# The first eight recurrent projections from the scaled input alone, with the projected shift added afterwards

### Which function is being tuned?

```python
mod = silu(c) @ w_ada + b_ada          # shift1, scale1, gate1, shift2, scale2, gate2
h = rmsnorm(x, g_norm1) * (1 + scale1) + shift1
z = h @ w_in                            # conf_v, conf_g, rnn_x, rnn_gate, mg_a, mg_b
u = conf_v * sigmoid(conf_g)            # causal depthwise conv of width 31, LayerNorm, silu, @ w_conf_out
xr = causal_dwconv(rnn_x, w_rnn_conv)   # width 4, then gates r and i and the scan
y_b = (scan(a, bx) * gelu(rnn_gate)) @ w_rnn_out
x = x + gate1 * ((sigmoid(mg_a) * y_a + sigmoid(mg_b) * y_b) @ w_out)
# then RMSNorm, scale2 and shift2, w_up, conv of width 3, gelu(gate) * value, w_down, final RMSNorm
```

### What does the change do?

- The scale slabs (`w_ada` 8 to 15) load into a buffer of their own, `WX`, which lies where `UP` will be. The weight ring starts with the eight slabs of `rx` 0 to 7, and the shift slabs (`w_ada` 0 to 7) load into `WX` after that.
- On the two prompt tiles ScalarE first makes `H = X * scale`. TensorE projects it with eight slabs, and ScalarE keeps the results in float32 in `RXF`.
- When the shift is there, TensorE multiplies the eight slabs by it (17 columns each), and ScalarE writes `RX = RXF + BET`. `H` is then made again with the shift, by VectorE for the first tile and by ScalarE for the second. The sample tile is projected from the full `H`.
- The first tile's part of `RXF` lies over `HG`, the second tile's in `XM`, which overlaps `YA` in the layout; the evictions of `hg` and `mgb` in the first pass wait for the shifted copies of it.
- The output semaphores `y_out` become 8 where they were 24.

```diff
+    WX = alloc("WX", [128, 8, 8 * 128], BF16)          # over UP
+    RXF = [alloc("RXF", [128, NEARLY, 512], F32), XM]  # over HG
...
             rms("n1", 0, pass_tiles(0)[0])
             for k in range(8):
-                adaln(8 + k)
-                adaln(k)
+                adaln_early(8 + k)
...
+                        def early_tile(js, ct):
+                            bs = [bank(rx_a, "early", j, ct.idx) for j in js]
+                            for k in range(8):
+                                w.wait_ge(*h_a.at("scaled", ct.idx, k))
+                                for j, b in zip(js, bs):
+                                    ins = e.matmul(PSB[b][:, 0:512], lhsT=got[j][0][:, k, :], rhs=hr(k, ct), start=(k == 0), stop=(k == 7))
...
+                        for j in range(NEARLY):
+                            got.append(slab(("w_in", 16 + j), 8))
+                            early_tile((j,), tiles[0])
...
+                        early_tile((0, 1, 2, 3), tiles[1])
+                        rms("n1", 0, tiles[2])
+                        for k in range(4):
+                            adaln_early(k)
+                        for j in range(4, NEARLY):
+                            early_tile((j,), tiles[1])
+                            for k in {4: (4, 5), 5: (6,), 6: (7,)}.get(j, ()):
+                                adaln_early(k)
+                        b = bank(beta_a)
+                        counts.bank["beta"] = b
+                        w.wait_ge(*shb_v.at())
+                        for j in range(NEARLY):
+                            for k in range(8):
+                                ins = e.matmul(PSB[b][:, 17 * j:17 * j + 17], lhsT=got[j][0][:, k, :], rhs=SHB[:, k, :], start=(k == 0), stop=(k == 7))
+                        ins.then_inc(*mm.up("beta"))
+                        for j in range(NEARLY):
+                            rx_tile("rx", j, *got[j], tiles[2], rx_a)
+                        proj("hg", (p, 0), ("w_in", 26), 8, hr, h1_ready, tiles, gelu_a)
...
+            def shifted(j, ct):
+                e.activation(out=ct.halo_w(RX, j, 3), in_=RXF[ct.idx][:, j, :], func=AF.Identity, bias=BET[:, j, 16:17], scale=1.0).then_inc(*rx_a.up("rx", 0, j, ct.idx))
...
+                        for j in range(5):
+                            early_out(j, tiles[0])
+                            squares("n1", 0, tiles[1], 2 * j, min(2 * j + 2, 8))
+                        rms("n1", 0, tiles[1], 8)
+                        for ch in range(8):
+                            if ch < 3:
+                                early_out(5 + ch, tiles[0])
+                            scaled(tiles[1], ch)
+                        rms("n1", 0, tiles[2])
+                        for j in range(NEARLY):
+                            early_out(j, tiles[1])
+                            for k in {4: (4, 5), 5: (6,), 6: (7,), 7: ()}.get(j, (j,)):
+                                adaln(k)
+                        w.wait_ge(*mm.at("beta"))
+                        e.activation(out=BET, in_=PSB[counts.bank.get("beta", 0)][:, 0:136].rearrange("p (k t) -> p k t", t=17), func=AF.Copy).then_inc(*beta_a.up())
+                        for k in range(8):
+                            modulate("n1", 0, tiles[1], k)
+                            rx_out(k, tiles[2])
...
+                        for j in (0, 1):
+                            for ct in tiles[:2]:
+                                shifted(j, ct)
...
+            w.wait_ge(*mm.at("early", NEARLY - 1, 0))
+            for ch in range(8):
+                ct = pass_tiles(0)[0]
+                e.tensor_scalar(out=ct.flat2(H, ch), in0=ct.flat2(X, ch), scalar1=modp(ct, 1, ch), scalar2=modp(ct, 0, ch),
+                                op0=ALU.mult, op1=ALU.add).then_inc(*h_v.up("n1", 0, 0, ch))
...
+            for fc in range(8, 16):
+                e.dma_start(out=WX[:, fc % 8, :], in_=dram["w_ada"][fc]).then_inc(*early_in[fc % 8].up(fc))
             feed(1)
+            for fc in range(8):
+                w.wait_ge(*mm.at("ada", 8 + fc))
+                e.dma_start(out=WX[:, fc, :], in_=dram["w_ada"][fc]).then_inc(*early_in[fc].up(fc))
...
-                                w.wait_ge(*slab_in[17 % NWB].at(17))
+                                w.wait_ge(*early_in[5].at(13))
```

More of the change, by code:

```diff
@@ L33 @@
 NREST = 4
+NEARLY = 8
 DOWNS = ((0, 0), (0, 2), (1, 1), (1, 1), (1, 1), (0, 0), (0, 0), (0, 0))
@@ L66 @@
 KLIST = gate_klist()
+ORDER = ("r0 k0 k1 k2 k3 m0 r1 r2 p0 r3 G0 u0 k4 u1 r4 v0 X0 G1 u2 v1 k5 S0 k6 X1 r5 k7 v2 r6 G2 u3 r7 X2 d0 d1 G3 "
[3 rows of a table added]
 class Counts:
@@ L192, in build @@
     off[0] = gt_at
+    SHB = alloc("SHB", [128, 8, 17], BF16)
+    off[0] = gt_at
     FS = alloc("FS", [128, 48, NS, 2], F32)
@@ L196, in build @@
     CTs = GT[1][:, 0:136].rearrange("p (k t) -> p k t", t=17)
+    BET = GT[2][:, 0:136].rearrange("p (k t) -> p k t", t=17)
     FX = alloc("FX", [128, 16], F32)
@@ L202, in build @@
     UP = alloc("UP", [128, 32, NB + NPH + 10 * NS], BF16)
+    up_end = off[0]
+    off[0] = region
+    WX = alloc("WX", [128, 8, 8 * 128], BF16)
+    off[0] = up_end
     US = alloc("US", [128, 2, 4, NPH + 2 * NS], BF16)
@@ L209, in build @@
     RX = alloc("RX", [128, 10, 3 + TP + NS * 11], BF16)
+    hg_at = off[0]
     HG = alloc("HG", [128, 10, NCMAX], BF16)
+    off[0] = hg_at
+    RXF = [alloc("RXF", [128, NEARLY, 512], F32), XM]
     off[0] = early
@@ L272, in build @@
         u_in = [sig("u_in%d" % i, 16) for i in range(8)]
+        early_in = [sig("early_in%d" % i, 16) for i in range(8)]
         s_in = [sig("s_in%d" % i, 16) for i in range(8)]
@@ L276, in build @@
         cso_out, csn_out, st_out = sig("cso_out", 16), sig("csn_out", 16), sig("st_out", 16)
-        y_out = [[sig("y_out%d_%d" % (t, i), 16) for i in range(8)] for t in range(3)]
+        y_out = [sig("y_out%d" % i, 16) for i in range(8)]
         mm, sqmm = sig("mm"), sig("sqmm")
@@ L288, in build @@
         norm_v, h_a = sig("norm_v"), sig("h_a")
+        shb_v, beta_a = sig("shb_v"), sig("beta_a")
         csn_p, mgb_a, old_a, uh_a = sig("csn_p"), sig("mgb_a"), sig("old_a"), sig("uh_a")
@@ L304, in h_done @@
         def h_done(since, p, ti, ch):
-            return h_v.at(since, p, 2, 7) if ti == 2 else h_a.at(since, p, ti, ch)
+            if ti == 2:
+                return h_v.at(since, p, 2, 7)
+            if (since, p, ti) == ("n1", 0, 0):
+                return h_v.at("n1", 0, 0, ch)
+            return h_a.at(since, p, ti, ch)
         def ffn_plan():
@@ L345, in mix_plan @@
         def mix_plan():
-            order = ("r0 k0 k1 k2 k3 m0 r1 r2 p0 r3 G0 u0 k4 u1 r4 v0 X0 G1 u2 v1 k5 S0 k6 X1 r5 k7 v2 r6 G2 u3 "
[4 rows of a table removed]
+            order = ORDER
             names = {"r": "rx", "k": "conv4", "v": "vg", "u": "u", "G": "gates", "X": "scan", "m": "mgb", "L": "lnstat",
@@ L445, in adaln, with adaln_early @@
                 mm.also("slab", m)
+            def adaln_early(fc):
+                b = bank(mod_a, fc)
+                counts.bank[("ada", fc)] = b
+                w.wait_ge(*const_v.at("ctb"))
+                w.wait_ge(*early_in[fc % 8].at(fc))
+                for k in range(8):
+                    ins = e.matmul(PSB[b][:, 0:17], lhsT=WX[:, fc % 8, 128 * k:128 * k + 128], rhs=CTb[:, k, :], start=(k == 0), stop=(k == 7))
+                ins.then_inc(*mm.up("ada", fc))
             def rms_open(since, p, ct):
@@ L559, in pe_program @@
                     if what == "rx" and i == 0 and p == 0:
-                        first = (("rx", 0, 16, rx_a), ("hg", 0, 26, gelu_a), ("rx", 1, 17, rx_a), ("hg", 1, 27, gelu_a), ("mgb", 0, 44, mgb_a))
                         got = []
[L562 to L570, removed]
+                        def early_tile(js, ct):
[4 more added lines that the diff above has]
+                                    ins = e.matmul(PSB[b][:, 0:512], lhsT=got[j][0][:, k, :], rhs=hr(k, ct), start=(k == 0), stop=(k == 7))
+                                    if k == 7:
+                                        counts.bank[("early", j, ct.idx)] = b
+                                        ins.then_inc(*mm.up("early", j, ct.idx))
@@ new lines, in pe_program @@
+                        for j in range(NEARLY):
+                            got.append(slab(("w_in", 16 + j), 8))
+                            early_tile((j,), tiles[0])
+                            if j == 3:
+                                bq = rms_open("n1", 0, tiles[1])
+                            for ch in {3: range(5), 5: range(5, 8)}.get(j, ()):
+                                rms_ch(bq, tiles[1], ch)
+                            if j == 5:
+                                rms_close(bq, "n1", 0, tiles[1])
@@ L583, in pe_program @@
                                         rms_close(bq, "nf", p - 1, old)
-                    elif what == "rx" and i >= 2:
-                        proj("rx", (p, i), ("w_in", 16 + i), 8, hr, h1_ready, tiles, rx_a)
```

(86 more changed lines are left out.)

### What does the profiler show before the change?

The page is one execution under the profiler, slowest core; times in us unless marked ns, Lnnn a source line. Parts: engine busy times, 40 slices in busy tenths (PEclk is TensorE's granted clock), DMA queues, the critical chain, the costliest instruction groups (busy, mean ns, idle before and its releaser), DMA issues.

```text
span 1349.2 us, 27074 instructions; the slowest of 8 cores (1342.5 to 1349.2 us)
## 1 busy us (share of the span) xinstructions
PE 1268.6 (94%) x8620; PEld 633.6 (47%) x8620; DVE 985.1 (73%) x1381; ACT 836.9 (62%) x1431; POOL 367.5 (27%) x769
## 2 busy tenths in 40 slices
PE   2599999999999989999999999999999999999996
PEld 1245555555554445455554444455544444444442
DVE  1268796666585789979668777878767569968685
ACT  4558577776402868568576676878850387656463
POOL 3132122113311146436232322211021123425230
PEclk9989999999999989999999999999999999999998
DMA  9869566547989434564333766545378544645543
GB/s 182 163 79 133 79 84 94 84 81 108 189 173 208 91 65 70 80 128 71 62 62 45 165 144 99 78 79 82 56 137 174 94 77 63 96 77 78 79 79 125
DMA packets 111208, 138.78 MB, mean 103 GB/s; under 512 B 27472, under 2 KB 56160, under 8 KB 111072
## 3 DMA queue, kind: packets, MB, share of 16 engines
q0 software_dynamic: 66752, 99.81, 49.4%
q1 hardware_dynamic: 44320, 37.24, 9.8%
HBM read 213.88 MB, written 12.32 MB: 168 GB/s over the span
## 4 chain that ended last, share of the span: by engine, by line
PE 84%; DVE 5%; ACT 4%; issue 3%; DMA 3%; POOL 0%; DVEq 0%; ACTq 0%; POOLq 0%
PE psb L433 38%; PE psb L687 23%; PE psb L489 7%; PE psb L667 5%; PE psb L611 3%; DMA WB<-w_ada 3%; PE psb L628 2%; PE psb L554 2%; PE psb L458 2%; DVE TB L1292 1%; ACT H L768 1%; DVE TB L1294 1%; DVE X L1100 1%; PE psb L443 0%; ACT UPB L961 0%
## 5 line engine op out<-in xcount | busy, mean ns | idle before, releaser
L687 PE MATMUL psb<-H,WB 128*128 128x512 bf16 (+1 forms) x1920 | 362.0, 348 | 9.0 <-ACT TB L969 5.6
L433 PE MATMUL psb<-H,WB 128*128 128x512 bf16 (+1 forms) x1896 | 359.8, 349 | 1.0 <-ACT X L941 0.5
L687 PEld LDWEIGHTS psb<-H,WB 128*128 128x128 bf16 x1920 | 173.1, 98 | 193.6 <-issue 15.6
L433 PEld LDWEIGHTS psb<-H,WB 128*128 128x128 bf16 x1896 | 170.3, 98 | 182.9 <-issue 7.6
L961 ACT ACTIVATE UPB<-psb 128x512 bf16<-128x512 f32 (+1 forms) x240 | 130.5, 544 | 114.7 <-PE psb L687 111.2
L1292 DVE SCALAR_TENSOR_TENSOR TB<-UPB,PV,TB 128x1024 f32<-128x1024 bf16 (+2 forms) x160 | 142.9, 893 | 60.8 <-ACT TB L969 57.8
L969 ACT ACTIVATE TB<-psb,PV 128x512 f32<-128x512 f32 (+1 forms) x240 | 174.6, 730 | 1.1 <-DVE GV L1307 1.0
L1294 DVE SCALAR_TENSOR_TENSOR TB<-UPB,PV,TB 128x1024 f32<-128x1024 bf16 (+2 forms) x160 | 144.0, 900 | 16.7
L1389 POOL DMA_DIRECT2D WB<-w_in x104 | 56.1, 540 | 256.7 <-PE psb L433 122.0
L1095 DVE SCALAR_TENSOR_TENSOR X<-psb,MOD,X 128x512 f32<-128x512 f32 x128 | 91.9, 747 | 43.9 <-PE psb L489 42.8
L433 PE MATMUL psb<-GV,WB 128*128 128x512 bf16 (+1 forms) x640 | 122.2, 347 | 0.1
(11 more groups left out here) (148 smaller groups left out, 1715.6 us busy)
## 6 DMA issues: line engine op xcount, KB each, us to landing
WB<-w_in POOLq DMA_DIRECT2D x104, 256.0 KB, 5.0
WB<-w_up POOLq DMA_DIRECT2D x96, 256.0 KB, 4.3
X<-xT SPq DMA_DIRECT2D x48, 256.0 KB, 5.6
WB<-w_ada POOLq DMA_DIRECT2D x48, 256.0 KB, 6.9
WB<-w_dn POOLq DMA_DIRECT2D x48, 256.0 KB, 4.3
yT<-X SPq DMA_DIRECT2D x32, 256.0 KB, 2.3
WB<-w_ro POOLq DMA_DIRECT2D x32, 160.0 KB, 4.6
UP<-US SPq DMA_DIRECT2D x64, 64.0 KB, 3.8
```

The costliest lines, as they stand in the source:

```text
L433: ins = e.matmul(PSB[b][:, 0:ct.cn], lhsT=wt[:, k, :], rhs=rhs(k, ct), start=(k == 0), stop=(k == kc - 1))
L687: ins = e.matmul(PSB[b][:, 0:ct.cn], lhsT=wt[:, k, :], rhs=hr(k, ct), start=(k == 0), stop=(k == 7))
```

### What were the times without the change?

| | |
|---|---|
| time, median of 3 (lowest, highest) | 1349.9 us (1349.02, 1446.7) |
| the profiled execution, time and span of its slowest core | 1350.69 us, 1349.2 us |
| spans of the 8 cores | 1342.5 to 1349.2 us |
| TensorE busy | 1268.6 us (94%) |
| VectorE busy | 985.1 us (73%) |
| ScalarE busy | 836.9 us (62%) |
| GpSimd busy | 367.5 us (27%) |
| first projection of H on TensorE | at 44 us |
| chain that ended last: TensorE, DMA | 84%, 3% |

### What was predicted before the run?

The prediction took loading to bound the kernel where the change acts, and TensorE afterwards. 9 us and three slabs of 3.9 us make 21 us ahead, 14 us of it kept: 1336 us, range 1325 to 1352.

### What happened to the run time?

New time over old: 1.0032, so close to no change.

The changed kernel is slower: 1.0032 times the kernel before, 95% interval 1.0023 to 1.0042, median 1354.85 us against 1349.92 us. The profiled execution took 1353.48 us, with spans of 1346.3 to 1351.9 us over the cores. In some executions one die runs at a lower clock and the time is longer (1483.99 and 1497.37 us of the changed kernel); only the others are compared.

The account below looks back on a forecast made before the run.

Parts of the forecast that it names:

- The first projection at about 29 us: Start of the first stage: taking 2.1 MB of shift slabs from ahead, about 12 us at 178 GB/s, starts projecting near 29 us.
- Eight slabs through at 74 us: First projections: eight slabs done at about 74 us, where the kernel before has five through at about 83 us.
- paced by their own slabs alone: First tile: eight projections fill the time in which the second tile loads, paced by their own slabs.
- The product with the shift: After the early projections: TensorE multiplies eight slabs by the shift, about 3 us with nothing done before, counted in the 74.
- head start of 21 us: At the end of the eight slabs: 9 us earlier plus three slabs of 3.9 us make 21 us ahead.
- The stall for the next slab: After the eight slabs: they stay held until the small tile has used them, so the next comes some 3 us late.
- From there TensorE is the bound, 40.00 of 40 us busy, and a head start is kept: In the mix after the early slabs: TensorE is the bound, so its lead lasts; 14 us counted as kept of 21.
- The way to the other side, 1356 us: Where slabs are held: copies and second modulations pile up on ScalarE, the gate and scan chain starts later, TensorE stands; 1356 us.

### Why was the prediction wrong?

**The main cause.** In the mix of the first pass TensorE needs results of VectorE, and the change left VectorE's work as it was. From the start of the width-4 convolution of channel group 5 to the end of scan 1 VectorE takes 23.8 us before and 23.9 us after. Beside it, from the same start to the gate projections of group 3, TensorE had 20.1 us of its own list before (145.5 to 165.6 us) and has 12.4 us after (147.5 to 159.9 us), since two `rx` slabs that used to fill this time are already done. In the changed kernel it works some 7 us more before it needs the PSUM banks of group 3 again, which makes 19 us against 23.9; with the same 7 us the kernel before has 27 against 23.8 and never waits. ScalarE may take the results of group 3 only when scan 1 is through, so TensorE of the changed kernel stands 5.6 us near 167 us and loses 2.2 us more behind it at half clock. With two of four taps of VectorE's convolution left out in the first pass, that stretch of VectorE took 14.8 us and the wait was gone: the changed kernel fell from 1.0032 to 0.9966 of the kernel before, while the kernel before with the same work left out stayed at 0.9998. With 7.0 us less work on ScalarE the changed kernel stayed at 1.0035.

**The first projection at about 29 us: right, but not by its sum.** It was 29.1 us. Taking 2.1 MB of shift weights from ahead of it was worth 14.6 us. The forecast had 12 us from the bytes, and 44 less 12 is 32; it gave no term for the other 3.

**Eight slabs through at 74 us: mis-sized by 7.8 us.** It was 81.8 us. The second tile's input shares the DMA with the held slabs and the shift weights (193 to 203 GB/s in all), and the 64 matmuls of the first tile's eight projections took from 29.1 to 57.2 us. They were not paced by their own slabs alone, as forecast: the matmuls of the second tile's norm stand between them in TensorE's list, and TensorE waited 4.3 us for ScalarE's squares there. The second tile's eight projections took from 57.0 to 76.6 us, 19.6 us. The product with the shift took 1.8 us, with 3 predicted. Of the head start of 21 us 10.8 were there. The stall for the next slab was sized well, 3 us predicted and 2.3 measured (81.8 to 84.1 us).

**"From there TensorE is the bound, 40.00 of 40 us busy, and a head start is kept": the step that failed.** Those 40.00 us tell that in the kernel before nothing was late for TensorE. They don't tell how late it could be. The forecast did name VectorE, busy 30.25 of the same 40 us and unable to follow at once, but it had no term for a wait of TensorE; it kept 14 of 21 us without a sum for the 7. From 160 to 200 us, where the wait came, VectorE was busy 36.25 of 40 us in the kernel before. Idle time of each, stretches over 0.3 us, worked out from the traces (medians of the cores):

```
                                       before            after
VectorE, first convolution to 200 us   10.8 us from 78   4.5 us from 86
TensorE idle, 84 to 330 us              5.4 us           13.4 us
TensorE, lost at half clock, same       1.7 us            5.8 us
```

The change used up 6.3 us of VectorE's 10.8 us of waits, and that only offset most of its start 8.4 us later: scan 1 came 2.1 us later than before. On TensorE, 8.0 us more idle and 4.1 us more lost at half clock make 12.1 us, against a head start of 10.8 us. That leaves 1.3 us behind, and 3.3 us are measured at the first recurrent output matmul; the other 2.0 us are not accounted for. Of the 12.1 us, about 4 were lost before the gate projections of group 3 (2.4 idle, 1.7 at half clock) and the other 8 between those and the next group's. The head start was also not where VectorE could use it: TensorE had done `rx` 2 to 7 and not yet `hg` 0, `hg` 1 and `mgb` 0, so that the first gate projections, whose results VectorE needs, started 6.7 us later than before. This is a sum over the two traces; the clock's share of it was not isolated in a run.

**The way to the other side, 1356 us: the time was nearly right, its cause mostly not.** It said that copies and modulations pile up on ScalarE where the slabs are held, that the gate chain starts later, and that TensorE stands for it. The chain was late, 8.4 us at its start, and TensorE did stand. But with twelve copies left out nothing was gained, and with the first copies ahead of the modulations the chain started 6.0 us earlier, scan 1 only 1.9 us earlier, and the first recurrent output matmul at 329.4 us instead of 329.3. So the nearness of 1356 to 1354.85 us is luck in the main.

The Trainium skill, "Perfetto Trace Analysis", section "Optimization Strategies", advises to optimize the engines that block the critical path when the matmul engine idles for others. By that rule VectorE was the engine to relieve, and the trace agrees once ScalarE's own 7.95 us of waiting behind the named releaser is followed one step further.

### What carries over to other kernels?

A bound engine that is busy all the time says nothing about how near the next engine is. Before sending its work ahead, look for the places where it needs a result back: add up the next engine's work from the input that it gets to the result that is needed (23.9 us here), and compare it with what the bound engine can still do in between (27 us before, 19 us after). Work that is moved to the front no longer covers that time. Moving only the next engine's first input forward by 6.0 us gained nothing here, and exchanging two pieces of its work moved the wait from one result to another; taking work from it gained 0.66%.

### What did the runs show of the hardware?

A wait can cost more than its length. On core 0 of the changed kernel TensorE stood from 167.3 to 173.3 us. The granted clock was 0.5, the 1.2 GHz level, from 170.4 to 177.2 us, so 3.9 us of work ran at it. The weight loads of 512-column matmuls then followed each other every 0.43 us:

```profile
174.97 0.15 PEld L450 LDWEIGHTS psb<-H,WB 128*128 128x128 bf16 x1 [0.28 <-issue]
175.40 0.15 PEld L450 LDWEIGHTS psb<-H,WB 128*128 128x128 bf16 x1 [0.28 <-issue]
```

The Trainium skill, "TensorE: Matmul & The Clock Gate", section "Wait — 56ns, not 53.3ns?", gives 426.7 ns between starts of 512-column matmuls at the low level; the trace agrees with 0.43 us. Its section "HAM oscillation — how this bites in real kernels" describes a kernel whose matmuls start at half rate after each wait for a DMA; the trace agrees, here behind a wait for other engines. The price of such a wait is its 5.6 us and 2.2 us more by the median of the cores. Low clock that falls into the wait itself (2.9 of 6.8 us on core 0) costs nothing.

In the traces of the kernel before, of the changed kernel and of the changed kernel with two taps left out, eight cores each, every idle stretch of TensorE of over 1 us between 190 and 340 us for which the profile names no releaser (1.1 to 4.1 us) has the start of a packet of the queue that the page of the profile lists as q8, instruction, within 1.5 us of its own start. Such packets come every 3 to 18 us there, and no run tests whether TensorE waited for them.

Taking work from an engine that is busy 30.25 of 40 us changed nothing in the kernel before and was worth 0.66% after TensorE had been sent ahead. How much an engine binds depends on where the others stand, and the same row can't show it.
